# Output gate tiles of the matrix memory alternate with the second half of its values

### What is the reference?

```python
def mlstm_mixer(x, w_in, b_ig, b_fg, head_g, w_out):
    proj = x @ w_in
    q, k, v, o, ig, fg = jnp.split(proj, M_SPLITS, axis=-1)      # v: 1024 columns, o: 1024 columns
    ...
    h = mlstm_chunkwise(q, k, v, log_i, log_f)                    # 4 heads, keys of 128, values of 256
    h = (h - mu) * lax.rsqrt(var + LN_EPS) * head_g.reshape(M_HEADS, M_DV)
    h = h.reshape(B, S, D_MODEL).astype(x.dtype)
    return (jax.nn.sigmoid(o) * h) @ w_out
```

### What does the change do?

The first four gate blocks move in the stream: each value block of the second half is followed by one gate block, and the last four gate blocks come after. TensorE multiplies a value block and then a gate tile, in turn. The gate tiles keep banks 0 to 3, which the first half of the values had, while the second half of the values is in banks 4 to 7. ScalarE opens three gate tiles, then copies the second half of the values, then opens the other five. Within a gate tile the product of the high weights now comes ahead of that of the low ones. Waits are renumbered accordingly. The amount of computation is the same.

```diff
--- before.py
+++ after.py
@@ -106,6 +106,22 @@
 
 
 PLAN, N_BLOCKS = plan()
+BESIDE_VALUES = 4
+
+
+def value_block(phase, b):
+
+    return PLAN[phase].first + (2 * b if phase == "v2b" else b)
+
+
+def gate_block(i):
+
+    return PLAN["v2b"].first + (2 * i + 1 if i < BESIDE_VALUES else PLAN["v2b"].blocks + i)
+
+
+def gate_sums_read(i):
+
+    return PLAN["v2b"].before + i + 1 + (NT if i >= BESIDE_VALUES - 1 else 0)
 
 
 class Round:
@@ -886,7 +902,7 @@
                 ph, banks = PLAN[phase], VALUE_BANKS[phase]
 
                 def multiply(b, t, k):
-                    slot, tokens = (ph.first + b) % W_SLOTS, slice(t * P, t * P + P)
+                    slot, tokens = value_block(phase, b) % W_SLOTS, slice(t * P, t * P + P)
                     w = slice(k % 2 * T, k % 2 * T + T)
                     if k == 0 and banks[t] in ph.bank_read:
                         reader, count = ph.bank_read[banks[t]]
@@ -897,7 +913,7 @@
                     return pe.matmul(out, A_lo[:, k, tokens], W_hi[:, slot, w], start=False, stop=k == KD - 1)
 
                 for b in range(ph.tiles - 1):
-                    pe.wait_ge(w_lo, ph.first + b + 1)
+                    pe.wait_ge(w_lo, value_block(phase, b) + 1)
                     for k in (2 * b, 2 * b + 1):
                         for t in range(NT):
                             done = multiply(b, t, k)
@@ -905,11 +921,25 @@
                     if beside:
                         beside(b)
                 b = ph.tiles - 1
-                pe.wait_ge(w_lo, ph.first + b + 1)
+                pe.wait_ge(w_lo, value_block(phase, b) + 1)
                 for t in range(NT):
                     for k in (2 * b, 2 * b + 1):
                         done = multiply(b, t, k)
                     done.then_inc(block_done if t == NT - 1 else finished, 1)
+
+            def gate_tile(i):
+
+                bank, slot = i % ACC, gate_block(i) % W_SLOTS
+                reader, count = PLAN["o2"].bank_read[bank] if i < ACC else ("act", gate_sums_read(i - ACC))
+                pe.wait_ge(sums_read[reader], count)
+                pe.wait_ge(w_lo, gate_block(i) + 1)
+                both = PS[:, bank, 0:2 * SEEN].rearrange("p (a t) -> p a t", a=2)
+                for k in range(KD):
+                    w = slice(k * P, k * P + P)
+                    pe.matmul(both, W_hi[:, slot, w], A[:, k, :, LATE], start=k == 0, stop=False, skip_group_check=True)
+                    done = pe.matmul(PS[:, bank, 0:SEEN], W_lo[:, slot, w], A_hi[:, k, LATE], start=False, stop=k == KD - 1,
+                                     skip_group_check=True)
+                done.then_inc(block_done, 1)
 
             def norm_columns(source, bank):
 
@@ -1224,7 +1254,7 @@
                     if h >= 2:
                         pe.wait_ge(m_w, h - 1)
                     else:
-                        pe.wait_ge(by_act, PLAN["o2"].before + KD - 2 + 2 * h)
+                        pe.wait_ge(by_act, gate_sums_read(KD - 3 + 2 * h))
                     for j in range(NT):
                         width = T - MEMORY_FROM[j]
                         mm = pe.matmul(memory_scores(h, MEMORY_AT[j], width), MQK[:, 2 * h + 1, j * P:j * P + P],
@@ -1663,8 +1693,9 @@
                    late=lambda i: i < M_HEADS)
             value_product("v2a", v2a_summed, later_decays)
             pe.wait_ge(m_dec, M_HEADS)
-            value_product("v2b", v2b_summed)
-            from_a("o2", "x1", late=lambda i: True)
+            value_product("v2b", v2b_summed, gate_tile)
+            for i in range(BESIDE_VALUES - 1, KD):
+                gate_tile(i)
             matrix_memory()
             pe.wait_ge(mix_ready, 2 * KD + 4)
             back_residual(ROUNDS["out2"], lambda k: X[:, k, T - SEEN:], first=True)
@@ -1815,7 +1846,7 @@
                     if t < NT - 1:
                         act.wait_ge(finished, t + 1)
                     else:
-                        act.wait_ge(block_done, ph.last)
+                        act.wait_ge(block_done, value_block(phase, NT - 1) + 1)
                     groups = dst(t).shape[1]
                     act.activation(dst(t), PS[:, VALUE_BANKS[phase][t], :].rearrange("p (g c) -> p g c", g=groups),
                                    ACT.Copy).then_inc(by_act, 1)
@@ -2198,14 +2229,17 @@
             sums("qk2", gates_qk)
             decays((0, 1))
             decays((2, 3))
-            for phase, finished, heads in (("v2a", v2a_summed, slice(0, 2)), ("v2b", v2b_summed, slice(2, 4))):
-                token_values(phase, finished, lambda t: V2[:, t, heads, 0:M_DV])
-
-            def open_gate(i, bank, at):
+            token_values("v2a", v2a_summed, lambda t: V2[:, t, 0:2, 0:M_DV])
+
+            def open_gate(i):
                 act.wait_ge(late_summed, M_HEADS + i + 1)
                 act.activation(O2[:, i, T // 2 - SEEN:], O2[:, i, T // 2 - SEEN:], ACT.Sigmoid).then_inc(by_act, 1)
 
-            sums("o2", open_gate)
+            for i in range(BESIDE_VALUES - 1):
+                open_gate(i)
+            token_values("v2b", v2b_summed, lambda t: V2[:, t, 2:4, 0:M_DV])
+            for i in range(BESIDE_VALUES - 1, KD):
+                open_gate(i)
             matrix_memory()
             split_hi(3)
             mixed_hi(1)
@@ -2549,7 +2583,7 @@
 
             def late_sum(phase, i, out):
 
-                dve.wait_ge(block_done, PLAN[phase].first + i + 1)
+                dve.wait_ge(block_done, (gate_block(i) if phase == "o2" else PLAN[phase].first + i) + 1)
                 dve.tensor_reduce(out, PS[:, i % ACC, 0:2 * SEEN].rearrange("p (a t) -> p t a", a=2), mybir.AxisListType.X,
                                   ALU.add).then_inc(late_summed, 1)
 
@@ -2987,8 +3021,9 @@
     q_cols = np.concatenate([np.arange(h * HD, h * HD + HD) for h in Q_ORDER])
     stream = [_blocks(w) for w in (fq, fk, ff, sq, sk, px, fg)] + [_token_blocks(fv)]
     stream += [_blocks(w) for w in (sv, sg, pg, a["w_out"][0], wm[:, 0:1024])]
-    stream += [_token_blocks(wm[:, 1024:1536]), _token_blocks(wm[:, 1536:2048])]
-    stream += [_blocks(wm[:, 2048:3072])]
+    stream += [_token_blocks(wm[:, 1024:1536])]
+    values, gate = _token_blocks(wm[:, 1536:2048]), _blocks(wm[:, 2048:3072])
+    stream += [np.stack([values, gate[:BESIDE_VALUES]], 1).reshape(-1, P, D), gate[BESIDE_VALUES:]]
 
     def rows(w):
         return w.reshape(-1, P, D)
```

### Where does the old version spend its time?

The page is one execution under the profiler, slowest core; times in us unless marked ns, Lnnn a source line. Parts: engine busy times, 40 slices in busy tenths (PEclk is TensorE's granted clock), DMA queues, the critical chain, the costliest instruction groups (busy, mean ns, idle before and its releaser), DMA issues.

```text
span 741.1 us, 9587 instructions; the slowest of 8 cores (735.2 to 741.1 us)
## 1 busy us (share of the span) xinstructions
PE 719.3 (97%) x3770; PEld 499.6 (67%) x3770; DVE 364.1 (49%) x517; ACT 299.1 (40%) x562; POOL 236.8 (32%) x194
## 2 busy tenths in 40 slices
PE   7999999999999999999979999999999999999996
PEld 5888888776778787778878556666666655743332
DVE  4374879056475415650024578666555646430002
ACT  5123343256489203332121456766545575311101
POOL 3897666620144464995683000000000000000000
PEclk8999999999999999999999999999999999999999
DMA  8543222310011122333359597655566578999993
GB/s 242 178 131 97 86 85 93 110 57 1 31 57 56 57 94 85 115 115 97 102 174 329 197 335 264 213 200 189 190 229 232 184 273 296 320 346 342 341 321 145
DMA packets 24628, 129.86 MB, mean 175 GB/s; under 512 B 4148, under 2 KB 4872, under 8 KB 13192
## 3 DMA queue, kind: packets, MB, share of 16 engines
q1 hardware_dynamic: 23552, 127.00, 51.0%
q10 hardware_dynamic: 1032, 2.25, 1.0%
HBM read 128.90 MB, written 0.26 MB: 174 GB/s over the span
## 4 chain that ended last, share of the span: by engine, by line
PE 87%; ACT 4%; DVE 3%; POOL 2%; DMA 2%; issue 1%; ACTq 0%; SPq 0%; DVEq 0%; POOLq 0%
PE PS L1318 20%; PE PS L1303 14%; PE PS L855 6%; PE PS L856 5%; PE PS L857 5%; PE PS L895 3%; PE PS L897 3%; PE PS L896 3%; PE PS L989 2%; PE PS L987 2%; PE PS L988 2%; PE PS L1039 1%; PE PS L1024 1%; POOL W_lo L741 1%; PE PS L1062 1%; DMA X<-in_x 1%
## 5 line engine op out<-in xcount | busy, mean ns | idle before, releaser
L741 POOL TENSOR_TENSOR W_lo<-W_raw,W_hi 128x1024 fp32r<-128x1024 f32 x61 | 152.5, 2500 | 5.1
L855 PE MATMUL PS<-A,W_hi 128*128 128x512 f32 x184 | 72.0, 392 | 1.4 <-POOL W_lo L741 1.3
L856 PE MATMUL PS<-A,W_lo 128*128 128x512 f32 x184 | 71.6, 389 | 0.0
L857 PE MATMUL PS<-A,W_hi 128*128 128x512 f32 x184 | 71.6, 389 | 0.0
L738 POOL TENSOR_TENSOR HOLD<-HOLD 1x1 f32<-1x1 f32 x61 | 15.6, 256 | 153.1 <-PE PS L1110 63.4
L739 POOL TENSOR_SCALAR W_hi<-W_raw 128x1024 fp32r<-128x1024 f32 x61 | 63.7, 1045 | 0.0
L2663 DVE TENSOR_TENSOR WB_lo<-RING_OWN,WB_hi 128x1024 fp32r<-128x1024 f32 x42 | 50.8, 1222 | 16.7 <-ACT WB_hi L1995 14.8
L1995 ACT ACTIVATE WB_hi<-RING_OWN 128x1024 fp32r<-128x1024 f32 x42 | 43.8, 1043 | 0.0
L855 PEld LDWEIGHTS PS<-A,W_hi 128*128 128x128 f32 x184 | 34.5, 188 | 10.2 <-issue 2.3
L857 PEld LDWEIGHTS PS<-A,W_hi 128*128 128x128 f32 x184 | 34.5, 188 | 7.3
L856 PEld LDWEIGHTS PS<-A,W_lo 128*128 128x128 f32 x184 | 34.6, 188 | 7.0
(11 more groups left out here) (456 smaller groups left out, 1518.8 us busy)
## 6 DMA issues: line engine op xcount, KB each, us to landing
RING_OWN<-in_wide_weights SPq DMA_DIRECT2D x34, 1024.0 KB, 9.1
W_raw<-in_weights SPq DMA_DIRECT2D x61, 512.0 KB, 3.4
RING_LATE<-in_wide_weights SPq DMA_DIRECT2D x18, 1024.0 KB, 6.8
RING_LAST<-in_wide_weights SPq DMA_DIRECT2D x10, 1024.0 KB, 21.4
W_raw<-in_wide_weights SPq DMA_DIRECT2D x6, 1024.0 KB, 6.1
X<-in_wide_weights SPq DMA_DIRECT2D x6, 1024.0 KB, 6.7
MIXED<-in_wide_weights SPq DMA_DIRECT2D x6, 1024.0 KB, 9.8
RING_MORE<-in_wide_weights SPq DMA_DIRECT2D x6, 1024.0 KB, 11.6
```

The source lines that it names most:

```text
L741: pool.tensor_tensor(W_lo[:, s, :], W_raw[:, r, :], W_hi[:, s, :].bitcast(F32), ALU.subtract).then_inc(w_lo, 1)
L855: pe.matmul(PS[:, bank, :], W_hi[:, slot, w], hi[:, kk, :], start=first, stop=False)
L856: pe.matmul(PS[:, bank, :], W_lo[:, slot, w], hi[:, kk, :], start=False, stop=False)
L857: done = pe.matmul(PS[:, bank, :], W_hi[:, slot, w], lo[:, kk, :], start=False, stop=last)
```

### How long did it take before?

| | |
|---|---|
| median of three runs | 743.66 us |
| profiled execution, span of its slowest core (core 2) | 741.1 us (all cores 735.2 to 741.1) |
| granted TensorE clock, mean, core 2 | 0.991 |
| TensorE busy | 719.3 us, 97% |
| VectorE / ScalarE / GpSimd busy | 364.1 / 299.1 / 236.8 us |
| GpSimd's low part of a block (L741) | 61 times, 152.5 us, mean 2500 ns |
| second half of the values | about 346 to 368 us |
| output gate tiles | about 368 to 392 us |

### What did the forecast say?

TensorE was taken as the bound until its split weights run out. Removing waits and half clock, 1.1 + 3.1 + 1.5 = 5.7 us, with the gain nearly whole at the end, gave 743.7 - 5.6 = 738.1 us, range 736.4 to 740.6.

### Did it help?

The edit cost 1.3% of the run time.

The changed kernel took 762.64 us (median of four executions, 752.88 to 778.55) against 743.53 us before (median of four, 742.87 to 853.98). The ratio of the comparison is 1.0127, 95% interval 1.0092 to 1.0163: slower, by 1.3%. The ratio leaves out executions in which cores differ much in granted clock, so it rests on those of 752.88 and 753.05 us, in which all eight cores of the changed kernel ran their last part at a lowered clock.

A forecast was written before the change was run, and what follows sets the result against it.

The forecast's parts named there:

- The waits and their sum: Second half of values through gate tiles: removed 1.1 + 3.1 + 1.5 = 5.7 us, all on the path to matrix memory.
- lets GpSimd stay ahead of TensorE: Value block paired with gate tile: 7.7 us of TensorE against 7.2 us of splitting, so no wait is left.
- waits of 1.1 and 3.1 us: TensorE's waits for split weights in the gate tiles, 1.08 and 3.07 us before the change, were to vanish.
- some 1.5 us of half clock: Start of the memory scores: clock of 0.54 for about 3.3 us after the second wait, costing about 1.5 us, removed.
- The gain does reach the end: From matrix memory to the end: gain expected to arrive nearly whole, 5.6 us, since TensorE's later waits are short.
- without a wait the clock should stay at 1: Memory scores, after the removed second wait: granted clock stays at 1 instead of falling to 0.54.
- The range: Whole kernel: 736.4 to 740.6 us; within 2% 0.97, faster by over 2% 0.01, slower by over 2% 0.02.
- the counter-case: Values: last weight blocks land late beside earlier wide transfers, clock drops for some 10 us; gain lost, about 747 us.

### Why was the prediction right here and wrong there?

**The waits and their sum were right.** The prediction was that pairing each value block with a gate tile lets GpSimd stay ahead of TensorE, so that waits of 1.1 and 3.1 us and some 1.5 us of half clock vanish, 5.7 us in all, and the kernel takes 738.1 us. In the trace of the changed kernel TensorE has no wait left between the values and the matrix memory, the granted clock there is 1.00 where it had been 0.54, and the matrix memory begins 6.1 us earlier (385.73 instead of 391.86 us).

**The gain does reach the end when the clock holds.** That the gain would be carried through the rest of the kernel was right under this condition: in the four executions on one chip in which no core lost its clock the changed kernel took 736.6, 737.6, 737.8 and 738.6 us, 0.992 of the kernel before (0.9901 to 0.9939) on the same chip, on both sides of the 738.1 us that were forecast.

**The step that failed: "without a wait the clock should stay at 1".** It was said of the stretch behind the wait and held there, and the sum took it for the whole kernel: it had no term for a lower clock later on. In this kernel the output product of the window attention and the MLP behind it are the last part; a core "fell" if its granted clock dropped there or earlier and stayed down, and a pair is two neighbouring cores (0 and 1, 2 and 3, and so on), which always fell or held together. The main cause of the measured loss is a lowered TensorE clock in this last part: from about 651 us to about 746 us the granted clock is 0.81, between the two levels of 1.2 and 2.4 GHz (0.81 of 2.4 is 1.95 GHz). With it the changed kernel went from 6.7 us ahead at 646 us to 10.0 us behind at the end. That the clock makes this difference is shown by one execution of the changed kernel, all of whose cores run the same program: core 1 and core 2 began that output product at 644.8 and 645.4 us, then core 2 fell to 0.81 and ended at 749.1 us, while core 1 held 1.00 and ended at 732.8 us. A group of 48 products that takes 45.9 us at 1.00 takes 55.6 us at 0.81. The time is that of the slowest core, so one pair of eight cores suffices: executions with one fallen pair, two or four all took about 751 to 753 us where the fall came near 651 us.

**The range had no room for it, and the counter-case named the wrong place.** The way to the other side that was named, weight blocks landing late while the values are computed and a dropped clock there, did not occur: the last split ended 1.5 us ahead of need. A lowered clock further down was visible as a possibility in the measured times of before, one of whose first three executions took 853.98 us against 743, and no row of the trace of before explained it. That was taken for noise. In later executions of the kernel before, times of 754.97 to 831.98 us came with fallen pairs, so it was most likely the same lowered clock.

**The fall is more frequent with the change, but not every fall is its doing.** In three sets of executions a pair fell in 13 of 17 executions of the changed kernel (4 of 4, 5 of 5, 4 of 8) and, counting the one of 853.98 us, in 6 of 34 of the kernel before (1 of 4, 2 of 7, 3 of 23). When a core fell can be estimated from its span and mean clock, if it runs at 0.995 until the fall and at 0.8125 after it: at span x (mean - 0.8125) / 0.1825, which comes within 7 us of the trace where the clock had no other dip. By this estimate three of the 13 (at about 45, 250 and 340 us) and two of the 6 had begun before the second half of the values, near 346 us, where the two kernels begin to differ. So had the one of 853.98 us, whose cores are not on record: it lost 110 us, and at 0.8125 a core loses at most 0.1875 us in each, which takes some 590 us. Without these it is 10 of 14 against 3 of 31. With the sets kept apart and the executions taken as independent, chance alone would give so uneven a split with a probability of 0.0007; without the first set, which raised the question, with 0.016. One chip carries most of it: 5 of 5 against 2 of 7. On the chip of the third set the changed kernel fell in 1 of 5 such executions.

The Trainium skill, in "TensorE: Matmul & The Clock Gate", Part 1, describes a peak-current limiter that takes a whole die to 13/16 of the clock, 1.95 GHz, once a third core of that die runs dense matmuls. The level agrees with the trace (0.81). The reach agrees in part: in one execution a pair fell while the other pair of the same die held 1.00 (mean clocks 0.972 and 0.972 beside 0.991 and 0.997), but on two of the three chips of the later executions every execution with a fall had both pairs of one die fallen. The condition does not agree: in 28 of 34 executions of the kernel before no pair fell at all, with TensorE 97% busy in the profiled one.

**Why the change makes the fall more frequent is not settled.** It needs no interleaving: the old order with a shortened wait also had a fallen pair in 4 of 5 executions, in three of them late in the kernel. It is not simply the lost rest: with 4.2 us of rest for TensorE on every core before the matrix memory a pair still fell in 4 of 6 executions, and with a rest of 6.7 us ahead of the queries of the second layer, before the last dense part, in 6 of 6, in the traced one near 627 us.

A further reading is that the two cores of a pair now begin the dense (back-to-back) float32 products of the last part closer together. The spans of a pair's cores differ by 2.6 to 5.3 us in the profile of the kernel before and by 0.2 to 3.2 us in that of the changed kernel, where all pairs fell. This is argued and not shown, and two things on record stand against it as the whole cause. In four executions of the changed kernel in which every pair held, the spans of a pair's cores differ by 0.1 to 3.3 us, no more than where all fell. On the chip where the changed kernel fell in 5 of 5 executions, only cores 0 to 3 fell in it; the pairs of cores 4 to 7, whose spans differ by 0.4 to 1.8 us, held every time. A rest of 3.8 us on the odd cores alone, made to test it, decides nothing: a pair fell in 1 of 13 executions beside 4 of 8 without a rest, but by the estimate the one and three of the four had begun before the place of the rest. Each core's time also counts from its own first instruction, so no trace shows how close two cores are in real time. What else sets cores 0 to 3 of that chip apart no run tests.

### What carries over to other kernels?

A saving on an eight-core kernel whose TensorE is 97% busy has to be read together with the granted clock of every core to the end of the span, since a part far behind the change can lose more than the change gains: here 6 us won near 390 us and 17 us lost after 650 us. One slow outlier among the times of the kernel before is a warning that the kernel is near such a fall; it belongs in the range and the rivals. And if the fall comes in only some executions, say in how many, and compare both those with it and those without it: the ratio was 1.0127 in one comparison and 0.992 in another, for the same pair of kernels. Ask also when the fall began: one that comes before the two kernels differ says nothing about the change, and a core's span and mean clock give an estimate of it without a trace.

### What did the runs show that was not expected?

- The lowered clock comes to pairs of cores, 0 and 1, 2 and 3, 4 and 5, 6 and 7, and to both cores of a pair together. In the first trace of the changed kernel all four pairs fell, at 650.9 to 653.5 us of each core's own time, 0.1 to 0.2 us apart within a pair. On the second and third chip of the experiments, whenever a pair fell, so did the other pair of the same die.
- It costs some 14 to 17 us when it begins near 651 us and more when it begins earlier: executions of the changed kernel with mean clocks of 0.82 to 0.94 on a pair took 767 to 841 us.
- A rest of TensorE of 6.7 us (core 0), with half clock behind it, did not protect the dense products that follow: the granted clock was 0.50 from 616 to 621 us, 0.92 on average over the next 5 us as it came back to 1.00, and 0.84 over the 6 us after that, on its way to 0.81.
- A rest of 3.8 us on four of eight cores costs nothing against the kernel before (ratios 0.9998 and 1.0002 where no pair fell): with the half clock behind it, it gives back just what the interleaving had won.
